# Sparse attention, the top-256 search: the scalar engine counts one block of each batch by signs, and the last block's final rounds are placed beside later head pairs

**Profile.** How to read it: one execution, slowest core, us unless ns; L and a number is a source line. 1 busy time by engine, 2 the same in 40 slices (tenths; PEclk the granted TensorE clock), 3 DMA queues, 4 the chain that set the end, 5 groups by cost and what they waited for, 6 DMA issues and landing times.

```text
span 3318.9 us, 62695 instructions
## 1 busy us (share of the span) xinstructions
PE 2989.5 (90%) x25842; PEld 2382.0 (72%) x25842; DVE 1720.3 (52%) x2367; ACT 1034.6 (31%) x1530; POOL 1454.6 (44%) x1457
## 2 busy tenths in 40 slices
PE   5988587898999999998999789999868999999997
PEld 5734355686887788876678678888757878877886
DVE  4488896375555444457233055565544534343345
ACT  2255365513112112214332154555322211211212
POOL 1201000053656655566456245555343555565553
PEclk6899898998999999998999889999978999999998
DMA  5300000242222322221432211121031111112111
GB/s 203 125 1 14 1 1 1 90 152 89 65 79 74 90 73 64 80 82 46 170 127 91 95 65 55 61 75 55 30 102 32 51 51 41 40 46 59 44 41 71
DMA packets 230038, 226.84 MB, mean 68 GB/s; under 512 B 16430, under 2 KB 198273, under 8 KB 229825
## 3 DMA queue, kind: packets, MB, share of 16 engines
q1 hardware_dynamic: 216368, 177.27, 17.4%
q10 hardware_dynamic: 13457, 46.45, 3.9%
HBM read 185.67 MB, written 37.75 MB: 67 GB/s over the span
## 4 chain that ended last, share of the span: by engine, by line
PE 43%; issue 19%; POOL 19%; DVE 9%; DMA 4%; ACT 2%; POOLq 1%; DVEq 0%; SPq 0%; ACTq 0%; PEldq 0%; PEld 0%
POOL w_hi L149 10%; POOL w_lo L151 9%; PE ps L139 7%; PE ps L141 7%; PE ps L140 7%; DMA w_raw<-in_f_w_up_dram 2%; PE ps L2447 2%; DVE d_junk L1368 2%; PE ps L1142 2%; PE ps L2459 2%; DMA w_raw<-in_f_w_down_dram 2%; PE ps L1165 1%; PE ps L1154 1%; PE ps L2372 1%; PE ps L2496 1%
## 5 line engine op out<-in xcount | busy, mean ns | idle before, releaser
L149 POOL TENSOR_TENSOR w_hi<-w_raw,ones 128x128 fp32r<-128x128 f32 (+1 forms) x568 | 470.0, 828 | 1168.2 <-PE ps L141 1008.6
L749 DVE SCALAR_TENSOR_TENSOR uc<-u,pc,uc 128x1024 f32<-128x1024 f32 x176 | 276.4, 1571 | 598.5 <-ACT uc L733 586.2
L139 PE MATMUL ps<-hn_hi,w_hi 128*128 128x512 f32 x1408 | 553.4, 393 | 27.3 <-POOL w_lo L151 19.0
L151 POOL TENSOR_TENSOR w_lo<-w_raw,w_hi 128x128 fp32r<-128x128 f32 (+1 forms) x568 | 555.9, 979 | 44.5
L140 PE MATMUL ps<-hn_lo,w_hi 128*128 128x512 f32 x1408 | 550.4, 391 | 0.0
L141 PE MATMUL ps<-hn_hi,w_lo 128*128 128x512 f32 x1408 | 550.1, 391 | 0.0
L732 ACT ACTIVATE u<-ps 128x1024 f32<-128x1024 f32 x88 | 90.5, 1028 | 939.8 <-PE ps L141 935.1
L139 PEld LDWEIGHTS ps<-hn_hi,w_hi 128*128 128x128 f32 x1408 | 265.8, 189 | 91.3 <-issue 18.9
L141 PEld LDWEIGHTS ps<-hn_hi,w_lo 128*128 128x128 f32 x1408 | 265.7, 189 | 56.0
L140 PEld LDWEIGHTS ps<-hn_lo,w_hi 128*128 128x128 f32 x1408 | 266.0, 189 | 54.3
L139 PE MATMUL ps<-g_hi,w_hi 128*128 128x512 f32 x704 | 279.9, 398 | 10.7 <-POOL w_lo L151 9.7
(11 more groups left out here) (357 smaller groups left out, 5463.3 us busy)
## 6 DMA issues: line engine op xcount, KB each, us to landing
w_raw<-in_f_w_up_dram SPq DMA_DIRECT2D x88, 512.0 KB, 3.9
f_ada_w<-in_ada_w_dram SPq DMA_DIRECT2D x48, 512.0 KB, 4.0
rwkv_scratch<-rp_stage ACTq DMA_DIRECT2D x48, 512.0 KB, 3.0
w_raw<-in_f_w_down_dram SPq DMA_DIRECT2D x176, 128.0 KB, 2.2
rc_raw<-rwkv_scratch SPq DMA_DIRECT2D x32, 512.0 KB, 3.7
d_r<-in_ada_w_dram ACTq DMA_DIRECT2D x24, 512.0 KB, 5.6
ada_w<-in_ada_w_dram SPq DMA_DIRECT2D x16, 512.0 KB, 8.5
xin<-in_x_dram SPq DMA_DIRECT2D x8, 512.0 KB, 7.4
```

The costliest lines, as they stand in the source:

```text
L139: pe.matmul(out, w_hi, x_hi, start=first, stop=False)
L149: pool.tensor_tensor(hi, raw, one, ALU.mult).then_inc(k.w_hi_done, 1)
L151: pool.tensor_tensor(k.w_lo[s][:, tiles, :], raw, hi.bitcast(F32), ALU.subtract).then_inc(k.w_split if n else k.w_half, 1)
L749: dve.scalar_tensor_tensor(out=c[wi][:, :], in0=u[wi][:, tap:tap + S], scalar=k.pc[:, bass.ds(i * (2 * FF_TILES) + col, 1)], in1=c[wi][:, ...
```

**Timings so far.**

- time, median of 3 runs: 3328.7 us (3326.47 to 3330.17)
- profiled execution: its own time / its span: 3320.62 us / 3318.9 us
- mean granted TensorE clock: 0.948
- PE busy: 2989.5 us (90%)
- PEld busy: 2382.0 us (72%)
- DVE busy: 1720.3 us (52%)
- ACT busy: 1034.6 us (31%)
- POOL busy: 1454.6 us (44%)
- chain that ended last: PE 43%, issue 19%, POOL 19%, DVE 9%, DMA 4%, ACT 2%
- counts of the search on that chain (line 1368): 2% of the span

**Reference program.**

```python
def block(args):                              # one of 8 blocks of 128 queries
    qa, qi, wi, start = args
    rel = jax.nn.relu(jnp.einsum('bqhd,bsd->bqhs', qi, k_idx))
    score = jnp.einsum('bqh,bqhs->bqs', wi, rel).astype(jnp.float32)
    score = jnp.where(admissible[None], score, -jnp.inf)
    _, idx = lax.top_k(score, k_top)          # k_top = 256
    ckv_sel = jax.vmap(lambda cb, ib: cb[ib])(c_kv, idx)
    ...
    logits = jnp.einsum('bqhc,bqkc->bqhk', qa, ckv_sel).astype(jnp.float32)
    logits = logits - slopes[None, None, :, None] * dist[:, :, None, :]
    p = jax.nn.softmax(logits, axis=-1).astype(ckv_sel.dtype)
    return jnp.einsum('bqhk,bqkc->bqhc', p, ckv_sel)
```

**Patch.** In batch 0 DVE counts blocks 2, 3 and 4 and ACT counts block 5; in the first 20 rounds of batch 1 DVE counts block 7 and ACT counts block 6. ACT counts by one activation with the function Sign and a sum along the row (`sign_act`); the sum of signs stands in for the count. DVE's update of the candidates takes three small instructions as before (two to make the flips, one to apply them; two instead of three where ACT has no part). Ahead of pair 0 there are 19 rounds instead of 14, with ACT's signs placed between the 24 copies that it makes there; the other 13 go one to a pair beside pairs 0 to 12. The masks of blocks 2 to 5 are made one at a time behind pairs 13 to 16. Batch 1 goes one round to a pair beside pairs 17 to 36; the last 12 rounds of block 6 follow on DVE beside pairs 37 to 45, its mask behind pair 46; the last 12 rounds of block 7 lie beside pairs 48 to 53, and its mask behind pair 54. For a block that ACT counted, the mask takes one more count and ten small instructions (`next_word`).

```diff
+    SIGNED = (5, 6)
+    COMMON = 20
+    SEARCHES = (((2, 3, 4), 5, 0, BITS), ((7,), 6, 0, COMMON), ((6,), None, COMMON, BITS), ((7,), None, COMMON, BITS))
...
@@ act_attention
                 act.activation(o_t[:, m, :], src[:, :], ACT.Copy, scale=q_scale[:, m:m + 1]).then_inc(sem["pre_sb"], 1)
+            for i in range(EARLY):
+                if min(4 * i // 3 + 1, 3 * PAIRS - 1) == o:
+                    sign_act(act, 0, i)
...
             if 0 <= A - 1 < NP:
                 transposes_act(act, A - 1)
+            if round_with(A) is not None:
+                sign_act(act, *round_with(A))
             if A < NP:
                 exp_act(act, A)
...
+    def sign_act(act, i, r):
+        s = SEARCHES[i][1]
+        searched(act, i, r)
+        act.activation(signs[:, 0:keys(s)], dist_of(s), ACT.Sign, bias=word_of(s).bitcast(F32), scale=-1.0,
+                       accum_out=count[:, s - 2:s - 1]).then_inc(sem["sign"], 1)
+
+    def look(dve, i, r):
+        searched(dve, i, r)
+        for j, s in enumerate(SEARCHES[i][0]):
+            n = counts_at(i, r) + j
+            if n >= 2:
+                dve.wait_ge(sem["count"], n - 1)
+            dve.tensor_scalar(junk[n % 2][:, 0:keys(s)], dist_of(s), word_of(s).bitcast(F32), None, ALU.is_ge, ALU.add,
+                              accum_out=count[:, s - 2:s - 1]).then_inc(sem["count"], 1)
+
+    def settle(dve, i, r):
+        own, signed, first, last = SEARCHES[i]
+        cols = slice(own[0] - 2, own[-1] - 1)
+        bit = float(1 << (BITS - 1 - r)) if r else -1.0
+        dve.wait_ge(sem["count"], counts_at(i, r) + len(own))
+        dve.tensor_scalar(flip[:, cols], count[:, cols], TOPK - 0.5, bit, ALU.is_lt, ALU.mult).then_inc(sem["flip"], 1)
+        if signed is not None:
+            one = slice(signed - 2, signed - 1)
+            dve.wait_ge(sem["sign"], signs_at(i, r) + 1)
+            dve.tensor_scalar(flip[:, one], count[:, one], keys(signed) - 2 * TOPK + 1.5, bit, ALU.is_gt, ALU.mult
+                              ).then_inc(sem["flip"], 1)
+            cols = slice(min(cols.start, one.start), max(cols.stop, one.stop))
+        dve.wait_ge(sem["flip"], flips_at(i, r) + (1 if signed is None else 2))
+        dve.scalar_tensor_tensor(out=cand[:, cols], in0=flip[:, cols], scalar=(1 << (BITS - 1 - r)) >> 1, in1=cand[:, cols],
+                                 op0=ALU.bitwise_xor, op1=ALU.bitwise_xor).then_inc(sem["cand"], 1)
...
+    def search_end(dve, s):
...
+        above_dve(dve, s, aboves + 1)
+        if s in SIGNED:
+            next_word(dve, s)
+            dve.wait_ge(sem["next"], 10 * SIGNED.index(s) + 10)
+            above_dve(dve, s, aboves + 2)
...
-    EARLY = 14
+    EARLY = 19
+    SECOND, ALONE, LAST = 2 * PAIRS + 1, 2 * PAIRS + 1 + COMMON, 6 * PAIRS
+
+    def round_with(A):
+        if A < BITS - EARLY:
+            return 0, EARLY + A
+        if SECOND <= A < ALONE:
+            return 1, A - SECOND
+        return None
+
+    def rounds_alone(A):
+        if ALONE <= A < LAST - 2:
+            at = lambda n: COMMON + (BITS - COMMON) * (n - ALONE) // (LAST - 2 - ALONE)
+            return 2, range(at(A), at(A + 1))
+        if LAST <= A < LAST + 6:
+            at = lambda n: COMMON + (BITS - COMMON) * (n - LAST) // 6
+            return 3, range(at(A), at(A + 1))
+        return 2, range(0)
+
+    def masked_in(A):
+        return {13: (2,), 14: (3,), 15: (4,), 16: (5,), LAST - 2: (6,), LAST + 6: (7,)}.get(A, ())
...
         search_begin(dve, 0)
         for i in range(EARLY):
-            search(dve, 0, i)
+            look(dve, 0, i)
+            settle(dve, 0, i)
...
         for A in range(NP):
             s = A // PAIRS
             n = keys(s)
+            if A and round_with(A - 1) is not None:
+                settle(dve, *round_with(A - 1))
...
-            if A == 2 * PAIRS:
+            if A == SECOND:
                 search_begin(dve, 1)
-            elif A < 6 * PAIRS:
-                for i in rounds_in(A):
-                    search(dve, 0 if A < 2 * PAIRS else 1, i)
-            if A == 2 * PAIRS - 1:
-                search_end(dve, 0)
-            if A == 6 * PAIRS - 1:
-                search_end(dve, 1)
+            if round_with(A) is not None:
+                look(dve, *round_with(A))
+            i, alone = rounds_alone(A)
+            for r in alone:
+                look(dve, i, r)
+                settle(dve, i, r)
+            for m in masked_in(A):
+                search_end(dve, m)
```

More of the change, by code:

```diff
@@ L893, in dsa_stage @@
     small = sb(perm, "small", [P, 3, A_HEADS])
[L894 to L898, removed]
+    cand = sb(perm, "cand", [P, 6], I32)
+    flip = sb(perm, "flip", [P, 6], I32)
+    count = sb(perm, "count", [P, 6])
+    above = sb(perm, "above", [P, 6])
+    tied = sb(perm, "tied", [P, 1], U8)
+    word = sb(perm, "word", [P, 6], I32)
     q_lat = lat[:, 0:2 * S].rearrange("p (t n) -> p t n", n=S)
@@ L934, in dsa_stage @@
     junk = [sb(scratch, f"junk{i}", [P, S], U8) for i in range(2)]
+    signs = sb(scratch, "signs", [P, 7 * P], BF16)
     diag = sb(scratch, "diag", [P, IDX_HEADS, P])
@@ L948, in dsa_stage @@
         "x1_ps", "relu1", "acc1", "x2_ps", "relu2", "diag", "y_ps", "y_sb",
-        "init", "cand", "count", "accept", "took", "above", "equal", "rank", "beyond", "below", "masked",
+        "init", "cand", "count", "sign", "flip", "next", "above", "equal", "rank", "beyond", "below", "masked",
         "qk_ps", "x_min", "x_exp", "t_ps", "t_sb", "pv", "rsum", "o_sb")}
@@ L974, in dsa_stage, with step_of, counts_at, signs_at @@
     BITS = 32
+    SIGNED = (5, 6)
+    COMMON = 20
+    SEARCHES = (((2, 3, 4), 5, 0, BITS), ((7,), 6, 0, COMMON), ((6,), None, COMMON, BITS), ((7,), None, COMMON, BITS))
+    def step_of(i, r):
+        return sum(last - first for _, _, first, last in SEARCHES[:i]) + r - SEARCHES[i][2]
+    def counts_at(i, r):
+        return sum(len(own) * (last - first) for own, _, first, last in SEARCHES[:i]) + len(SEARCHES[i][0]) * (r - SEARCHES[i][2])
+    def signs_at(i, r):
+        return r if i == 0 else BITS + min(r, COMMON)
+    def flips_at(i, r):
+        return step_of(i, r) + signs_at(i, r if i < 2 else COMMON)
+    def word_of(s):
+        return cand[:, s - 2:s - 1]
     def units(batch):
@@ L1345, in search_begin @@
             dve.wait_ge(sem["y_sb"], NU2)
-            dve.wait_ge(sem["masked"], len(BATCHES[0]))
         else:
@@ L1350, in search_begin @@
             dve.memset(dist_of(s)[0:CHUNK, keys(s) - CHUNK:keys(s)], INADMISSIBLE).then_inc(sem["init"], 1)
[L1351 to L1357, removed]
+        if b == 0:
+            dve.memset(cand[:, :], 0).then_inc(sem["init"], 1)
@@ L1358, in search, with searched @@
+    def searched(eng, i, r):
         if r:
[L1359 to L1362, removed]
-        else:
[L1364 to L1398, removed]
@@ L1400, in dsa_stage @@
-    EARLY = 14
[L1402 to L1406, removed]
+            eng.wait_ge(sem["cand"], step_of(i, r))
+        else:
+            eng.wait_ge(sem["init"], (5, 7)[i])
+    def sign_act(act, i, r):
[3 more added lines that the diff above has]
+                       accum_out=count[:, s - 2:s - 1]).then_inc(sem["sign"], 1)
@@ new lines, in above_dve, with next_word @@
+    def above_dve(dve, s, n):
+        dve.tensor_scalar(junk[0][:, 0:keys(s)], dist_of(s), word_of(s).bitcast(F32), None, ALU.is_gt, ALU.add,
+                          accum_out=above[:, s - 2:s - 1]).then_inc(sem["above"], 1)
+        dve.wait_ge(sem["above"], n)
+    def next_word(dve, s):
+        n0 = 10 * SIGNED.index(s)
+        w, key = lambda c: word[:, c:c + 1], word_of(s)
+        dve.tensor_scalar(tied[:, :], above[:, s - 2:s - 1], TOPK - 0.5, None, ALU.is_ge).then_inc(sem["next"], 1)
+        dve.tensor_scalar(w(0), key, BITS - 1, 1, ALU.arith_shift_right, ALU.bitwise_or).then_inc(sem["next"], 1)
+        dve.tensor_scalar(w(1), key, 65535, None, ALU.bitwise_and).then_inc(sem["next"], 1)
+        dve.tensor_scalar(w(2), key, 16, None, ALU.arith_shift_right).then_inc(sem["next"], 1)
+        dve.wait_ge(sem["next"], n0 + 4)
+        dve.tensor_tensor(w(3), w(1), w(0), ALU.add).then_inc(sem["next"], 1)
+        dve.wait_ge(sem["next"], n0 + 5)
+        dve.tensor_scalar(w(4), w(3), 16, None, ALU.arith_shift_right).then_inc(sem["next"], 1)
+        dve.wait_ge(sem["next"], n0 + 6)
+        dve.tensor_tensor(w(5), w(2), w(4), ALU.add).then_inc(sem["next"], 1)
+        dve.wait_ge(sem["next"], n0 + 7)
+        dve.tensor_scalar(w(0), w(5), 16, None, ALU.logical_shift_left).then_inc(sem["next"], 1)
+        dve.wait_ge(sem["next"], n0 + 8)
+        dve.scalar_tensor_tensor(out=w(1), in0=w(3), scalar=65535, in1=w(0), op0=ALU.bitwise_and, op1=ALU.bitwise_or
+                                 ).then_inc(sem["next"], 1)
+        dve.wait_ge(sem["next"], n0 + 9)
+        dve.copy_predicated(key, tied[:, :], w(1)).then_inc(sem["next"], 1)
@@ new lines, in search_end @@
+    def search_end(dve, s):
```

(20 more changed lines are left out.)

**Outcome.** New time over old: 0.9884, so faster.

The changed kernel takes 3289.1 us (median of 4 runs, 3287.56 to 3293.19) against 3328.7 us for the kernel before, run beside it: a ratio of 0.9884 with a 95% interval of 0.9864 to 0.9903. The kernel before also had one slow run of 4160.2 us, which is left out here. In a later measurement on one chip it was 3286.3 against 3320.2 us, a ratio of 0.9902 (0.9887 to 0.9918). The profiled execution has a span of 3287.3 us at a mean granted clock of 0.954, 31.6 us less than the span before; DVE is busy 53.6 us less (1666.7), ACT 45.8 us more (1080.4), and PE's busy time has hardly moved (2996.5).

What follows compares the result with a forecast made beforehand. The search was taken to bound the stage where DVE is full and PE waits. Pair 17 earlier (-17), pairs 17 to 36 slower (+8) and the last masks split (-5) gave -14 us: 3315 us, range 3302 to 3332.

Steps and rivals of the forecast that it cites:

- the holes: Between 340 and 380 us and between 520 and 540 us: DVE full, PE waiting behind masks made in a lump after pairs 15 and 47.
- The first hole: Masks behind pair 15: spread over pairs 13 to 16, where PE has work, pair 17 expected about 17 us earlier.
- DVE's wait of 6.4 us for batch 1's scores: Expected to go, as the scores are asked for one pair later; part of pair 17's 17 us.
- Pair 0, forecast 3 us late: Ahead of pair 0 ACT's copies march with DVE's rounds, so pair 0 was expected some 3 us later.
- I expect 0.4 us a pair lost, 8 us: Beside pairs 17 to 36 one Sign a pair takes ACT to about 18 of 20 us, so ACT sets the pace.
- The 1.24 us: Price of one Sign pass on ACT, taken from the exponential with its accumulator read, 1.04 + 0.19 us at 896 columns.
- The second hole: Masks behind pair 47: splitting the last two, with block 7's last rounds later, gives back about 5 of 15 us.
- The slower way that the prediction named: Sign costs 1.24 us in all 33 pairs, +41 us against some 25 us closed: about 3345 us; slower by over 0.2%: 0.12.

**Why the prediction was right on the holes and wrong on the size.**

The prediction said faster, 3315 us with a range down to 3302; the kernel took 3289.1 us and, in a later measurement, 3286.3. The forecast gain of 14 us was 32 us in the traces and 34 to 40 us in the medians.

**The main cause** is where the masks are made. Before, DVE turned four blocks into masks in one stretch behind pair 15 and two behind pair 47, and PE, whose next matmuls need the minimum and the reciprocals of row sums that DVE makes behind the masks, stood still for 24.0 us at the first of these places and 16.6 us at the second. After, each mask is made behind a pair of its own, while PE still has matmuls of neighbouring pairs or of batch 1's scores: the longest waits are 2.3 and 3.3 us at the first place, 5.2 and 3.0 us at the last two masks. With the masks put back in lumps (blocks 6 and 7 then also sharing their last 12 rounds) and everything else kept, signs included, the kernel took 0.9971 of the time before (0.9958 to 0.9985) instead of 0.9884 and 0.9902, and its last pair started 24.7 us later than in the changed kernel, of the 32.4 us that the change had won there. With the placing kept and every Sign taken away, it took 0.9896 and, beside the changed kernel on one chip, 0.9908 against 0.9902. The name of the change, counting by signs, is thus the lesser part of it.

**The first hole, forecast about as large as it was.** The prediction put pair 17 at 17 us earlier; it came 19.1 us earlier. That the masks, spread over pairs 13 to 16, would be made while PE has work holds. That DVE's wait of 6.4 us for batch 1's scores would go because they are asked for one pair later holds by name alone: with the masks in lumps and the scores asked for just as late, DVE waited 7.0 us at the same place for the logits of pair 17, which stand behind the last score matmuls in PE's list. After the change PE has done these matmuls by 353.2 us, while DVE is busy with block 5's mask until 356.9, so this time too was won by the spreading. That 17 came so near to 19.1 is partly luck.

**Pair 0, forecast 3 us late, was 8.9 us late, and pairs 0 to 12 made it up.** ACT's copies march in step with DVE's rounds, as the prediction said, but this cost three times what it had put. The chain of waits shows it (start, duration, what), first before:

```profile
231.15 27.47 PE ps L1238 x64
258.62 3.47 PE ps L1244 x16
```

After:

```profile
234.40 1.03 ACT d_signs L1387 x2
235.43 0.92 ACT h L1332
236.39 3.70 PE ps L1255 x8
240.09 27.48 PE ps L1258 x64
...
267.60 1.11 ACT d_o_t L1336
268.71 0.92 ACT d_signs L1387 x2
...
270.05 2.10 DVE d_junk L1396 x6
...
272.62 1.03 ACT d_signs L1387 x2
```

The same 64 matmuls of PE start at 240.1 instead of 231.2 us and end at 267.6 instead of 258.6: the whole delay lies ahead of them, where a copy on ACT waits its turn behind a Sign, and the Sign for a round of DVE. Behind them 5.3 us pass until pair 0 in both kernels, in the changed one with a copy, a Sign and a last round. But five of the 18 rounds had moved ahead of the pairs and those left were lighter, so pairs 0 to 12 took 56.9 instead of 65.7 us, and pair 13 started within 0.1 us of where it did before.

**The step that failed: "I expect 0.4 us a pair lost, 8 us" beside pairs 17 to 36.** These pairs won 6.9 us instead (79.3 against 86.1 us), which is 15 of the 18 us missing from the sum. That ACT would set the pace was right: it is busy 18.6 to 19.1 of 20 us there, and with each Sign made twice the stretch took 99.1 us, 0.99 us more for each extra pass. What was wrong is the pace. A loss of 0.4 us a pair follows from none of the prediction's figures: ACT busy 12 of 20 us at 4.2 us a pair is 2.5 us, and 1.24 us of Sign and read make 3.8 us, which is less than 4.2. DVE, which had set the old pace, lost one of its two counts, and the sum credited nothing for that. The 1.24 us were also too much, as they add durations of rows as if they followed each other. ACT's own list in the changed kernel shows that they don't (start, duration, instruction):

```profile
379.00 1.03 ACT L1387 ACTIVATE d_signs<-d_dist,d_cand 128x896 bf16<-128x896 f32 x1
379.93 0.19 ACT L1387 ACTIVATION_READ_ACCUMULATOR d_signs<-d_dist,d_cand 128x1 f32 x1
380.03 0.60 ACT L1305 ACTIVATE d_r<-d_r,d_small 128x384 f32<-128x384 f32 x1
380.53 0.19 ACT L1305 ACTIVATION_READ_ACCUMULATOR d_r<-d_r,d_small 128x1 f32 x1
380.62 0.60 ACT L1305 ACTIVATE d_r<-d_r,d_small 128x384 f32<-128x384 f32 x1
381.13 0.19 ACT L1305 ACTIVATION_READ_ACCUMULATOR d_r<-d_r,d_small 128x1 f32 x1
381.36 1.09 ACT L1290 ACTIVATE d_r<-ps 128x384 f32<-128x384 f32 x2
382.34 1.03 ACT L1387 ACTIVATE d_signs<-d_dist,d_cand 128x896 bf16<-128x896 f32 x1
```

All but the copies at 381.36 start 0.1 us before the one ahead of them ends, so Sign and read together hold ACT for 1.03 us, from 379.00 to 380.03. For a pair of block 2 the mean durations add up to 1.04 + 0.19 + 2 x (0.60 + 0.19) + 2 x 0.49 = 3.8 us, and this one took 3.34 us from Sign to Sign. Pairs 17 to 36 now take 3.96 us each in the mean, set by ACT, where DVE had set 4.31; with no Sign at all, and DVE counting both blocks, it is 4.17. So of the 6.9 us won, 4.2 are the signs'. The other 2.6 came without any; they go with an update of the candidates in two small instructions instead of three, but no run separates that. The Trainium skill, on its page ScalarE: Activation LUTs, section What ACT_TABLE_LOAD costs, states that activations in a row overlap by about 93 ns, and that one with a pointer as bias takes about 280 ns plus 0.833 ns for each element; an estimate from that is 1026 ns at 896 columns. The trace agrees: a Sign of 896 columns took 1035 ns, and the overlaps are 0.09 to 0.10 us.

**The second hole, about as forecast.** The prediction had 5 us given back of a hole that it put at 15 us; from pair 46 to 55 it was 6.3 us, of a wait of 16.6 us on PE. Pair 46 with block 6's mask takes 11.9 us and pair 54 with block 7's 10.2, against one hole of 23.3 us at pair 47 before.

**The slower way that the prediction named,** 1.24 us on the chain for each Sign in 33 pairs, didn't come about. In 20 of these pairs ACT had idled while DVE was full, and they took 79.3 us with the signs and 83.5 without; the other 13 took 56.9 and 59.9. The price is real once ACT is full, as the run with each Sign made twice shows.

**What stays open:** how much the signs add to the placing. Traces of the kernel with the signs and without them, taken twice, differ by 6.0 and 7.9 us at the last pair, the medians by 0.6 us, within the intervals. In the first two of these traces the signs win 4.6 us ahead of pair 0, 3.0 beside pairs 0 to 12 and 4.2 beside pairs 17 to 36, and lose 2.6 and 3.3 us where the masks of the blocks that ACT counted take a second count and ten small instructions. No run changed only the number of rounds ahead of pair 0, so what moving five of them there was worth is open too; pair 13 started 0.1 us later than before with the signs and 7.7 us later without.

**What to carry to other kernels.**

A block of work on one engine that the others wait for can cost nearly its whole length: here four masks in a row made PE wait 24.0 us. The same work cut into pieces and put behind successive tiles costs only what exceeds each tile's slack, here 2.3 and 3.3 us; look for that before making the work itself cheaper. When work moves to an engine with room, work out what each of the two engines then needs for one tile, from start to next start in its list, and take the larger one as the new pace; a loss or gain that isn't worked out so is a guess. When a change has two parts, each alone is worth a run: here the part that the change was named for was the smaller.

**What the runs showed of the hardware that was not expected.**

Sign and Exp alternate on ACT in 33 pairs, with Relu and Copy between them, and the attention shows a single table load (1.28 us), at the first exponential. The Trainium skill, on its page ScalarE: Activation LUTs, section What ACT_TABLE_LOAD costs, states that a load is paid at each switch to another set of functions. The one load here says that Sign needed no switch from Exp's set. An accumulator read of 0.19 us behind an activation adds about 0.1 us to the list, as it overlaps on both sides.

PE's granted clock fell at a wait of 2.3 us as it did at one of 24.0 us. In the kernel before it was 0.50, its lower level of 1.2 GHz, from 347.5 to 374.7 us: in most of the 24.0 us for which PE stood still, and in the first 5.4 us after it had resumed. In the changed kernel it was 0.50 from 347.7 to 351.0 us, from the end of the shorter wait on. There the 16 small matmuls of the row sums took 1.98 us, as they did after the wait of 24.0 us (1.97); those that began at 280.58 us in the kernel before, at a granted clock of 1.00, took 1.09 us.
